# Scan of a hybrid block: the two directions in turn within the products of values with the masked key products

## The diff under test

Inside `s_v` the loop over the two directions becomes the innermost one; the 64 products, their operands and the places of their results are the same.

```diff
                 pe.wait_ge(v_in[s], 16 * (c - s) + 32)
                 ready()
                 for par in range(2):
-                    for d in range(2):
-                        for a in range(2):
-                            for p in range(HP):
+                    for a in range(2):
+                        for p in range(HP):
+                            for d in range(2):
                                 mm = pe.matmul(B[par][K[d], a * W2 + p * C:a * W2 + (p + 1) * C], ak[s][K[d], par, p, a],
                                                V[s][K[d], hd(2 * p + par)], start=(a == 0 and p == 0), stop=False, skip_group_check=True)
                 mm.then_inc(q["v_sum"], 1)
```

## What the kernel has to compute

```python
def _wkv_step(S, inp):
    r, w, k, v, kk, a = inp
    sk = jnp.einsum('dbhvk,dbhk->dbhv', S, kk)
    S = S * w[..., None, :] - sk[..., None] * (kk * a)[..., None, :] + v[..., None] * k[..., None, :]
    y = jnp.einsum('dbhvk,dbhk->dbhv', S, r)
    return S, y

def wkv_bidir(s0, r, decay, kd, v, kk, a):
    ...
    S, ys = lax.scan(_wkv_step, s0, xs)     # direction 1 reads the tokens backwards
    y = ys[:, 0] + jnp.flip(ys[:, 1], axis=0)
    return S, jnp.moveaxis(y, 0, 1)
```

## Where the time went without the edit

| | us |
|---|---|
| time, median of 3 runs (lowest, highest) | 3041.75 (3033.0, 3047.52) |
| the profiled execution's own time | 3038.78 |
| span of the profile | 3037.2 |
| PE busy (share of the span) | 2553.0 (84%) |
| DVE busy | 1420.4 (47%) |
| PE busy from 753 to 1450 us, the scan | 613.2 of 697 |
| granted clock from 1032 to 1066 us, and from 1066 to 1100 us | 1.00 and 0.85 |

### One profiled run, no edit

The page is one execution under the profiler, slowest core; times in us unless marked ns, Lnnn a source line. Parts: engine busy times, 40 slices in busy tenths (PEclk is TensorE's granted clock), DMA queues, the critical chain, the costliest instruction groups (busy, mean ns, idle before and its releaser), DMA issues. The chain is left out here.

```text
span 3037.2 us, 66448 instructions
## 1 busy us (share of the span) xinstructions
PE 2553.0 (84%) x23969; PEld 1424.8 (47%) x23970; DVE 1420.4 (47%) x2182; ACT 769.1 (25%) x1303; POOL 643.5 (21%) x630
## 2 busy tenths in 40 slices
PE   7899999844888988888478762999999999999855
PEld 2344555433887877778234331333333333333322
DVE  4455322474555554455377764333333333333346
ACT  0111111102333332333223220233233333322223
POOL 1000000043344433332134331101010010010053
PEclk8899999976999999999799885999999999999978
DMA  6344211202001111110654422757994379598677
GB/s 242 120 149 140 74 62 47 97 0 74 24 24 38 31 31 31 31 31 21 245 143 121 138 70 87 278 210 262 361 412 181 126 275 389 222 345 345 235 299 274
DMA packets 129012, 477.39 MB, mean 157 GB/s; under 512 B 15960, under 2 KB 49112, under 8 KB 108826
## 3 DMA queue, kind: packets, MB, share of 16 engines
q1 hardware_dynamic: 59018, 311.88, 28.6%
q0 software_dynamic: 27696, 101.56, 9.3%
q10 hardware_dynamic: 42080, 60.89, 5.3%
HBM read 383.48 MB, written 90.80 MB: 156 GB/s over the span
## 5 line engine op out<-in xcount | busy, mean ns | idle before, releaser
L2128 PE MATMUL ex_S<-ex_wgu,ex_xT 128*64 x1280 | 567.3, 596 | 9.0 <-DVE ex_wgu L2312 8.0
L336 PE MATMUL prj_acc<-early_hT,prj_w 128*128 128x512 f32 (+1 forms) x1024 | 411.9, 561 | 10.0 <-DVE early_hT L448 10.0
L2128 PEld LDWEIGHTS ex_S<-ex_wgu,ex_xT 128*64 128x64 f32 x1280 | 175.6, 138 | 373.2 <-issue 372.4
L2150 PE MATMUL ex_O<-ex_wd,ex_hidT 128*64 x640 | 298.1, 609 | 25.7 <-ACT ex_hidT L2188 18.5
L2152 PE MATMUL ex_O<-ex_wd,ex_hidT 128*64 128x512 f32 x640 | 298.5, 610 | 0.0
L336 PEld LDWEIGHTS prj_acc<-early_hT,prj_w 128*128 128x128 f32 x1024 | 193.4, 191 | 212.1 <-issue 196.3
L2130 PE MATMUL ex_S<-ex_wgu,ex_xT 128*64 128x512 f32 x640 | 286.1, 600 | 0.0
L2200 ACT COPY ex_wd<-ex_wd 128x2048 f32 x80 | 152.0, 1900 | 521.9 <-issue 453.5
L2130 PE MATMUL ex_S<-route_wgu,ex_xT 128*64 128x512 f32 x640 | 281.2, 592 | 0.0
L2329 DVE COPY ex_y<-ex_O 128x512 f32<-128x512 f32 x160 | 110.6, 692 | 250.1 <-PE ex_O L2152 250.1
L991 PE MATMUL sc_B<-sc_dd,sc_w 64*64 64x64 f32 x3200 | 188.7, 221 | 11.2 <-issue 5.8
(11 more groups left out here) (398 smaller groups left out, 4477.3 us busy)
## 6 DMA issues: line engine op xcount, KB each, us to landing
ex_wgu<-in_w_e_gu SPq DMA_DIRECT2D x63, 2048.0 KB, 8.5
ex_wd<-in_w_e_down SPq DMA_DIRECT2D x63, 1024.0 KB, 9.2
eslots<-ex_y ACTq DMA_DIRECT2D x80, 512.0 KB, 7.4
prj_wa<-in_w_ada POOLq DMA_DIRECT2D x16, 1024.0 KB, 5.1
eslots<-mg_zf SPq DMA_DIRECT2D x32, 512.0 KB, 8.8
prj_w<-in_w_in SPq DMA_DIRECT2D x27, 512.0 KB, 3.4
sc_rk<-u SPq DMA_DIRECT2D x80, 128.0 KB, 3.0
mod_w<-in_w_ada SPq DMA_DIRECT2D x4, 2048.0 KB, 13.0
```

What stands on the lines that cost most here:

```text
L336: mm = pe.matmul(acc[s][:, b:b + tn], w[s][:, k, :], hT[:, k, t0:t0 + tn], start=(k == 0), stop=(k == KD - 1))
L2128: pe.matmul(S[s][0:C, :], xT[s][:, k, 0:C], wgu[:, bass.ds(n % GU, 1), k, :].rearrange("p o f -> p (o f)"), start=(k == 0), stop=(k == KD ...
L2150: pe.matmul(bank[0:C, :], hidT[:, k, 0:C], wd[:, bass.ds(n % DN, 1), k, at].rearrange("p o d -> p (o d)"), start=(k == 0), stop=(k == 1))
```

## Measured

Change in run time: -0.68%.

The kernel takes 3021.0 us (median of 12 runs, 3009.35 to 3033.68) against 3041.31 us before (12 runs). The ratio is 0.9932, 95% interval 0.9917 to 0.9947: 20.7 us less, between 16.1 and 25.2. The profiled execution took 3023.2 us, its span is 3021.6 us; PE is busy for 2530.2 us of it, before 2553.0. The instructions of every engine and their order are the same, except for the order within `s_v`.

A forecast was written before the change was run, and what follows sets the result against it. The prediction took TensorE as the busy engine in the scan, handed work once per level. Its terms, 15 × 0.6 + 4 × (1.1 to 2.2) + 1.3, gave 15 to 19 us; taking about 16 gave 3025.5 us, range 3014 to 3035.

The forecast's parts named there:

- The cause it named: Scan's value products: alternating directions starts one every 30 ns, not 49 ns, so a set shrinks from 3.0 to 1.7 us.
- the four turns: Four scan steps after TensorE stands still about 4 us: set at a lower clock, saving 1.1 to 2.2 us each.
- the ordinary steps: 15 scan steps: VectorE's masked start matrix ends the wait, so only about 0.6 us of 1.26 is gained each.
- TensorE's waits for nothing that the profile shows: TensorE's own issue gaps in the unrolled steps may swallow some of the saving, hence the low end, about 16 us.
- The last set: The set after the loop has nothing beside it and gives its full 1.26 us.
- The forecast's warning: New idle TensorE per step lowers the clock more often: five more 5 us half-clock stretches, about 3046 us; slower: 0.05.

## Review

### Why the prediction was right, and which of its terms were mis-sized

The forecast was 3025.5 us (3014 to 3035), faster by over 0.5% more likely than not. Measured were 3021.0 us, a ratio of 0.9932 (0.9917 to 0.9947). So the kernel became faster by more than 0.5%, to which the forecast gave 0.52. The cause it named holds. Its sum, 15 to 19 us of which it took 16, came out near 20.7 us in part by luck: the term of the four turns was too small, that of the ordinary steps too large.

**Main cause: the set of value products became shorter, because products of the two directions run at the same time on two halves of the array.** Each of the 20 steps of the scan has one set of 64 matmul instructions, two for each of its 32 calls. One direction after the other, an instruction started every 49 ns; in turn, every 29 ns. Each start still comes 58 ns after the last but one, the pace that one direction had before: the two directions overlap, and neither became faster by itself. TensorE's time in these 1280 instructions fell from 77.4 to 47.6 us. The Trainium skill says the same in TensorEngine Tiling (Array Packing), section Key Properties: different tiles can load weights and multiply in parallel. The trace agrees, also elsewhere: the products with the state, which use all four quarters in turn, start one every 15 ns.

**Ordinary steps, forecast 0.6 us each: the step failed in size.** Here `r_direct` is the group of products ahead of the set, `r_z` the group behind it, which needs VectorE's start matrix, and `r_x` the one behind that. The forecast saw rightly that the start matrix takes over as the last thing waited for, but left out the hand-over from its end to TensorE's start, 0.14 us in the step it looked at. From `r_direct` to the first `r_z` 14 steps went from about 4.14 to 3.71 us, and `r_x` came 0.45 to 0.6 us earlier: 6.7 us in all, where 9 us were forecast for 15. By the start of the next step less was left: 13 of these steps, without the one behind the first turn that was long before by chance, became 4.6 us shorter. The forecast had named TensorE's waits for nothing that the profile shows as what might swallow some; in the scan they grew by 1.4 us (30.3 to 31.7). Up to its `r_x` the last step gained 0.9 us. With the change left out at the turns of the loop and made everywhere else, the kernel was 7.9 us faster (3.0 to 12.8).

**The last set, forecast 1.26 us:** from its start to the next product it went from 3.50 to 2.21 us, 1.29 us. That product's group then stood still for 0.41 us, and the group behind it came 0.76 us earlier.

**The four turns of the loop, forecast 1.1 to 2.2 us each: too small.** TensorE stands still for about 4 us ahead of them, and the granted clock then falls to 1.2 GHz: products take 0.31 us, not 0.22. The forecast let the low clock last at least as long as the set and took only the set's own saving, or half of it. In the traces the set went from 5.31 to about 3.42 us, and the low clock also ended earlier, so that the products behind it ran at 2.4 GHz: together 12.5 us at four turns, 3.1 each. The granted clock over 35 us around a turn rose from 0.85 to between 0.90 and 0.95, that is from about 10.5 us at the low level to between 3.5 and 7 us. That a long DMA wait between the matmuls of a loop puts TensorE back to half its clock is what the Trainium skill says in TensorE: Matmul & The Clock Gate, section Loop structure matters more than you think. The trace agrees on the fall of the clock at a long wait, one for which it shows no cause; and here the wait itself didn't change (3.99 and 3.93 us), only what ran behind it.

The terms add up to 12.5 + 6.7 + 0.9 + 1.3 = 21.4 us, beside 20.7 measured over all runs. That they agree so well is partly chance: they come from two single executions, which differ by 20.9 us in the scan up to the start of its last step, some 2 us of it not from the change, and by 15.6 us as a whole.

**What stays open.** How the 20.7 us divide between turns and other steps is read from single traces. With the change made only at the turns the kernel was 8.8 us faster (3.6 to 14), with it only elsewhere 7.9 us (3.0 to 12.8); the intervals take in 12.5 and 8.9, and also two equal halves. The scans of the traces put more on the turns: the four steps that begin at one became 13.3 us shorter with the whole change and 14.4 us with the change at the turns alone. Nor is the link from the order to the clock strict: with the old order seven of eight turns had the long low stretch and one a short one, with the directions in turn none of the sixteen turns in four traces had it (granted clock 0.90 or more over 35 us). With the set doubled at the turns, the low clock still ended inside the set, so less work is not the reason; what the reason is stays open, and so does what TensorE waits for ahead of a turn. That kernel took 3037.05 us, 16 us more than the change, of which about 8 us are the doubled sets and 10.1 us longer waits of TensorE that nothing in the profile accounts for; what had been expected of it left the waits out.

**The forecast's warning,** that half a microsecond of idle TensorE per step could lower the clock, did not come true: 0.38 to 0.48 us of idle time appeared ahead of the first `r_z`, products there kept their 0.22 us, and the granted clock from 770 to 1075 us, nine such steps, was 1.00. The price that it gave, about 3046 us, does not follow from its terms either: five stretches of 5 us at half the clock lose 12.5 us, or 25 us if each loses 5 us, which makes 3038 or 3050.5 us.

### What to carry to other kernels

Where small products use one half of the partitions for input and output, put products of the two halves next to each other, and find sets that don't by their pace: 49 ns an instruction beside 29 ns for the same shape in the same trace. Price such a saving by what the next product waits for, not by the set alone, and look apart at places where the clock is low; there a denser order can be worth more than its own saving. A wait that shows up behind a saving need not be worth its length: when VectorE made the start matrix earlier, TensorE's wait for it was gone and the product behind the set came 0.65 us sooner in each step, but the scan became 3.0 us shorter and not 10 (the kernel 2.2 us, within the noise).

### What was not expected of the hardware

After a standstill of about 4 us, TensorE was busy without a gap in both orders, yet the low clock lasted about 10.5 us in the one, at seven turns of eight, and about 3.5 to 7 us in the other. And with 64 more matmul instructions in the set behind it, the standstill ahead of each turn was longer: 19.4 us at the four turns together, where the other five traces have 15.7 to 16.1 us.

The profile names nothing that TensorE waits for there. But at 23 of the 24 turns in the six traces the DMA queue named "instruction" starts two transfers of 16 KB between 2 us ahead of the standstill and 1.6 us into it: at the first turn after the change at 1077.9 and 1079.2 us, with the standstill from 1078.6 to 1082.5 us. That TensorE waits for them is not shown; no run changed them alone.
